# One transfer and one semaphore for each unit of a weight stream, in place of one for each pair of units

### What is the reference?

```python
mod = silu(c) @ w_ada + b_ada                  # shift, scale, gate (and the same for c_ctx)
h = rmsnorm(x) * (1 + scale) + shift           # the same for ctx
z = h @ w_in + b_in                            # 2048 x 9792: c_q, c_kv, k_pe, gates, q_s, k_s, v_s, merge gates
q_mla = rmsnorm(c_q) @ w_uq;  kv = rmsnorm(c_kv) @ w_ukv
a = dense_attention(q_mla, kv, k_pe) * silu(gate_a)        # latent + context keys
b = windowed_attention(q_s, k_s, v_s, sink) * silu(gate_b) # |i-j| <= 128, + context keys
y = sigmoid(mg_a) * (a @ w_ba) + sigmoid(mg_b) * (b @ w_bb)
out = rmsnorm(x + gate * (y @ w_out)) * final_g
```

### What was edited?

Each unit gets a semaphore of its own and a transfer of its own, of 128 rows of 4 KB. A unit's transfer is begun when the unit that lay in the same place is used, whatever the state of its neighbour. Places in memory, the order of the stream and the source's layout stay. TensorE and ScalarE wait for the unit's own semaphore.

```diff
-        raw_full = [sem(f"raw_full{s}") for s in range(SLOTS)]
+        raw_full = [sem(f"raw_full{s}") for s in range(2 * SLOTS)]
...
         @block.sync
         def _(sp):
+            def wait_free(g, half):
+
+                if HELD_BY[g] is not None:
+                    v = 2 * HELD_BY[g] + half
+                    if is_kv(v):
+                        wait_split(sp, v)
+                    if STREAM[v][0] != "ksv":
+                        sp.wait_ge(w_used, PLAIN_NO[v] + 1)
+
             def load(g):
 
                 s = SLOT_OF[g]
-                if HELD_BY[g] is not None:
-                    for v in (2 * HELD_BY[g], 2 * HELD_BY[g] + 1):
-                        if is_kv(v):
-                            wait_split(sp, v)
-                        if STREAM[v][0] != "ksv":
-                            sp.wait_ge(w_used, PLAIN_NO[v] + 1)
-                elif g in GROW:
+                if g in GROW:
                     sp.wait_ge(*{"scores": (mla_s, PAIRS), "values": (mla_lat, RT), "out": (tb_full, TB_NO["mla_out", 0] + 1)}[GROW[g][1]])
-                dst = raw[:, 2 * s:2 * s + 2, :] if s < RAWS // 2 else raw_more[s - RAWS // 2][:, :, :]
-                sp.dma_start(dst, ins["stream"][g]).then_inc(raw_full[s], 16)
+                for v in range(2):
+                    wait_free(g, v)
+                    sp.dma_start(unit(2 * g + v), ins["stream"][g][:, v, :]).then_inc(raw_full[2 * s + v], 16)
...
             def wait_raw(u):
-                pe.wait_ge(raw_full[SLOT_OF[u // 2]], 16 * FILL_NO[u // 2])
+                pe.wait_ge(raw_full[2 * SLOT_OF[u // 2] + u % 2], 16 * FILL_NO[u // 2])
...
             def split_hi(u):
-                act.wait_ge(raw_full[SLOT_OF[u // 2]], 16 * FILL_NO[u // 2])
+                act.wait_ge(raw_full[2 * SLOT_OF[u // 2] + u % 2], 16 * FILL_NO[u // 2])
```

### What does the profiler show before the change?

The page is one execution under the profiler, slowest core; times in us unless marked ns, Lnnn a source line. Parts: engine busy times, 40 slices in busy tenths (PEclk is TensorE's granted clock), DMA queues, the critical chain, the costliest instruction groups (busy, mean ns, idle before and its releaser), DMA issues.

```text
span 567.1 us, 9118 instructions; the slowest of 8 cores (563.8 to 567.1 us)
## 1 busy us (share of the span) xinstructions
PE 493.2 (87%) x3110; PEld 276.0 (49%) x3110; DVE 282.9 (50%) x485; ACT 143.2 (25%) x260; POOL 20.2 (4%) x20
## 2 busy tenths in 40 slices
PE   1579999999999999999988898899999998676662
PEld 0246676666766776544544333466546642222110
DVE  1054454636374776368676757353470327462222
ACT  1143140404323121132336473222240100001001
POOL 0021010101101010000000000000000000000000
PEclk9999999999999999999999998999999999999997
DMA  7999999999999998996999999998999999999981
GB/s 201 330 339 336 345 330 317 321 295 334 334 334 341 340 314 242 315 283 231 293 307 309 311 300 318 346 333 264 316 329 339 343 335 307 324 342 341 346 297 39
DMA packets 25771, 174.70 MB, mean 308 GB/s; under 512 B 3136, under 2 KB 3584, under 8 KB 6016
## 3 DMA queue, kind: packets, MB, share of 16 engines
q1 hardware_dynamic: 24000, 166.65, 88.5%
q10 hardware_dynamic: 1728, 7.47, 4.8%
HBM read 173.59 MB, written 0.52 MB: 307 GB/s over the span
## 4 chain that ended last, share of the span: by engine, by line
PE 61%; DMA 19%; SPq 6%; DVE 4%; issue 4%; ACT 3%; POOL 0%; ACTq 0%; DVEq 0%; POOLq 0%
PE ps L610 15%; PE ps L667 12%; DMA raw_more<-in_stream 10%; PE ps L656 9%; DMA raw<-in_stream 9%; PE ps L579 7%; SPq L532 6%; PE ps L730 3%; PE ps L719 3%; PE ps L662 2%; PE ps L744 2%; PE ps L842 1%; PE ps L822 1%; PE ps L627 1%; PE ps L702 1%
## 5 line engine op out<-in xcount | busy, mean ns | idle before, releaser
L610 PE MATMUL ps<-raw,own 128*64 128x512 f32 x448 | 110.8, 613 | 3.8 <-DVE zT L1099 2.0
L579 PE MATMUL ps<-raw,small 128*2 128x256 f32 x768 | 56.9, 399 | 17.7 <-DMA raw<-in_stream 17.7
L667 PE MATMUL ps<-w,hi 128*128 128x512 f32 x192 | 62.5, 407 | 0.2 <-issue 0.2
L656 PE MATMUL ps<-hi,w 128*128 128x290 f32 x256 | 57.1, 315 | 4.6 <-POOL w L560 4.0
L656 PEld LDWEIGHTS ps<-hi,w 128*128 128x128 f32 x256 | 41.5, 193 | 20.8 <-issue 20.8
L610 PEld LDWEIGHTS ps<-raw,own 128*64 128x64 f32 x448 | 27.4, 136 | 46.2 <-issue 43.6
L903 ACT COPY ada_rows<-ps 128x256 f32<-128x256 f32 x24 | 8.9, 372 | 147.4 <-PE ps L579 147.4
L667 PEld LDWEIGHTS ps<-w,hi 128*128 128x128 f32 x192 | 34.2, 188 | 17.7 <-issue 11.4
L656 PE MATMUL ps<-lo,w 128*128 128x290 f32 x128 | 38.5, 301 | 0.0
L667 PE MATMUL ps<-w,lo 128*128 128x512 f32 x96 | 37.7, 393 | 0.0
L1234 DVE TENSOR_TENSOR ckv<-ps,ckv 128x1024 f32<-128x1024 f32 x21 | 25.7, 1222 | 21.9 <-PE ps L667 21.9
(11 more groups left out here) (269 smaller groups left out, 725.9 us busy)
## 6 DMA issues: line engine op xcount, KB each, us to landing
raw<-in_stream SPq DMA_DIRECT2D x128, 1024.0 KB, 12.9
raw_more<-in_stream SPq DMA_DIRECT2D x23, 1024.0 KB, 31.6
x<-in_x SPq DMA_DIRECT2D x8, 772.0 KB, 14.2
w_uk<-in_w_uk ACTq DMA_DIRECT2D x1, 2048.0 KB, 15.6
w_uv<-in_w_uv ACTq DMA_DIRECT2D x1, 2048.0 KB, 15.6
bias_bc<-in_bias_bc ACTq DMA_DIRECT2D x15, 128.0 KB, 7.7
blob<-in_blob SPq DMA_DIRECT2D x1, 640.0 KB, 14.6
kpe_raw<-in_w_kpe SPq DMA_DIRECT2D x1, 512.0 KB, 16.3
```

Source lines behind the costliest of these rows:

```text
L579: ins_ = mm(ps[32 * k:32 * k + 2, bank, 0:MC], silu_c[:, 4 * a + k, :], unit(u)[:, k * MC:k * MC + MC], start=a == 0, stop=a == 3)
L610: ins_ = mm(ps[row:row + OWN, bank, :], tokens[:, k, :], unit(u)[:, k % 2 * N:k % 2 * N + N], start=k < 2, stop=k >= 2 * UNITS_OF[kind, c] ...
L656: ins_ = mm(ps[:, b + half, 0:HALF], wk[:, w_part, col:col + P], h[x_part][:, rows], start=kk == 0 and n == 0, stop=kk == 1 and n == 2)
L667: ins_ = mm(ps[:, b + t, :], h[x_part][:, rows], wk[:, w_part, kk * N:kk * N + N], start=kk == 0 and n == 0, stop=kk == 1 and n == 2)
```

### What were the times without the change?

| | |
|---|---|
| time, median of 3 runs | 571.46 us (571.24 to 597.49) |
| the profiled execution: time, span of its slowest core | 568.69 us, 567.1 us |
| TensorE matmul busy | 493.2 us (87%) |
| VectorE, ScalarE, GpSimd busy | 50%, 25%, 4% |
| bytes moved, mean rate | 174.70 MB, 308 GB/s |
| SyncE's queue, waits for TensorE ahead of a stream load | 338.9 us in 199 waits |
| TensorE, waits for a stream load | 43.3 us in 32 waits |
| the chain that ended last | PE 61%, DMA 19%, SyncE's queue 6%, DVE 4% |

### What was expected?

Bytes were taken to set the end, TensorE the stretch from 227 to 283 us. 571.5 us less 2.6 (1.6 and 1.0) plus 0.5 gave 569.4; expected 569.0 us, 8 times in 10 between 563.0 and 575.0.

### Faster or slower?

New time over old: 1.0277, so slower.

| | before | after |
|---|---|---|
| time, median of 4 runs each | 571.54 us | 586.88 us |
| ratio | | 1.0277, 95% interval 1.0251 to 1.0303 |
| span of the slowest core | 567.1 us (core 4) | 585.1 us (core 2) |

A forecast was written before the change was run, and what follows sets the result against it.

The forecast's parts named there:

- That bytes set the end: From 397 us on: DMA engines busy the whole time at 327 to 332 GB/s, TensorE waiting for units; same bytes after.
- The price of the smaller rows: Whole stream: 4 KB rows cost little that shows; 0.5 us put on all costs, including 151 more transfers and completion packets.
- The rival: Packet cost not hidden behind memory: 20 ns for each of 19,328 added packets, 24 us, 595 us; over 2% slower 0.08.
- The idle time in the middle: From 227 to 283 us, DMA share 0.84, 9 us idle; loads running ahead by one unit gain 1.6 us once.
- The 1.0 us at the end: Last pair's eight matmuls take 1.94 us after landing; with units, half run while the second unit arrives, saving 1.0 us.

### Why was the prediction wrong?

The prediction was 569.0 us, no change; measured were 586.88 us, 2.8% more, outside the range of 563 to 575 us. (Its own sum gave 569.4 us: 571.5, less 1.6 us for loads that run ahead and 1.0 us at the end, plus 0.5 us for smaller rows and more transfers.)

**The main cause** is the place of the rows in HBM. The stream is stored in pairs, one row of 8 KB holding 4 KB of the first unit and 4 KB of the second. A transfer of a pair read these rows whole. A transfer of one unit reads 4 KB out of every 8 KB, so its 128 rows lie at a pitch of 8 KB. With the changed kernel as it is, but its units contiguous in HBM, the time was 567.5 us against 567.9 us of the kernel before, ratio 0.9998 (0.9988 to 1.0008); with the rows 12 KB apart in place of 8 it was 0.9993 (0.998 to 1.0006). The number and the size of the transfers, their semaphores, their waits and their 4 KB rows are the same in all three. Only the place of the rows in HBM differs; contiguous rows and rows 12 KB apart are at the time of the kernel before, and rows 8 KB apart are not. So the pitch of 8 KB carries the whole loss. The three were not measured side by side but each against the kernel before on its own chip. With the 8 KB pitch and the two transfers of a pair begun together, on the chip of the contiguous units, the ratio was 1.0315 (1.0282 to 1.0349).

**How it shows in the trace.** The view by windows, from 28 to 57 us, of the kernel before (core 4), of after (core 2), and of the changed kernel with contiguous units (core 6):

```profile
28.00:57.00 29.00, 24.74 (x192) 16.48 (x184) 14.97 (x26) 11.85 (x21) 5.83 (x4) 1.00 1.00 337
```

```profile
28.00:57.00 29.00, 24.75 (x187) 16.52 (x188) 13.63 (x25) 9.56 (x17) 5.82 (x4) 0.78 0.99 294
```

```profile
28.00:57.00 29.00, 24.73 (x192) 16.72 (x187) 15.37 (x25) 11.83 (x20) 5.83 (x4) 1.00 1.01 335
```

The last two columns are to be read together: the DMA share is full in all three, and the rate falls from 337 to 294 GB/s and comes back to 335. The granted clock of 0.78 in the second line is of that core alone (core 4 has 1.00 and 297 GB/s in the same stretch), so it isn't the cause. Over the whole kernel, rate times length of each window up to 550 us gives 173.8 MB before and 168.1 MB after. The 5.7 MB that are missing take some 17.2 us at 330 GB/s, and the stream's last load landed 17.65 us later. Of these 5.7 MB, 1.8 are missing in the first 57 us and 2.3 from 397 to 454 us.

**That bytes set the end** was right, and it is why a loss of rate turned into time almost one for one.

**The price of the smaller rows** was set by packet size alone. From 8 to 24 us, with 251 packets of 2 to 8 KB among 821, the rate was 325 GB/s; from 460 to 500 us, with none, it was 321. On size that reading was good: with contiguous units and the pair's two loads begun together, the kernel took 0.15% or 0.9 us longer than before. With the 1.0 us that units win at the end (below), smaller rows and 151 more transfers cost by this estimate some 1.9 us, where 0.5 us was forecast: a small miss beside the one that counts. But those two rows of the profile say nothing of rows that skip half of what they pass in HBM, and the diff's source, the index of one unit within a pair, said that the new transfers do so. This is the step that failed: a term was missing from the sum, the price of the access pattern on the HBM side. It was put at nothing, within 0.5 us for all the costs of the new transfers, and it was 15 to 18 us (15.3 between the medians, 18.0 between the spans of the profiled executions).

**The rival** named for the slow side, 20 ns more for each added row packet and 24 us in all, had the size but not the cause. The stream's queue took 8,528 less 8,030 us of engine time more for 21,744 more packets, 23 ns each. With contiguous units the same 21,744 packets took 8,142 less 8,030, 112 us more, 5 ns each. So most of the 23 ns did not come from a packet's being small but from where the rows lay. These are figures of the slowest core of one execution each. Slower by over 2% had been given a chance of 0.08.

**The idle time in the middle** did shrink: the DMA share from 227 to 283 us rose from 0.84 to 0.92. In the changed kernel a part of that is only the slower packets, since the rate rose by no more than 281 to 287 GB/s. What the earlier start does by itself shows with contiguous units, and one stretch earlier. From 170 to 227 us, the kernel before (core 4), contiguous units with the earlier start (core 6) and without it (core 2):

```profile
170.00:227.00 57.00, 56.49 (x458) 38.68 (x457) 36.16 (x54) 12.99 (x23) 4.51 (x4) 1.00 0.94 309
```

```profile
170.00:227.00 57.00, 56.49 (x457) 38.64 (x458) 36.16 (x54) 13.01 (x23) 4.52 (x4) 1.00 0.97 323
```

```profile
170.00:227.00 57.00, 56.49 (x457) 38.68 (x456) 36.14 (x54) 12.99 (x23) 4.51 (x4) 1.00 0.96 308
```

The loads run ahead there by 14 GB/s for 57 us, 0.8 MB, while TensorE does the same work. From 227 to 283 us, where the forecast looked for it, the rate with contiguous units and the earlier start is 271 GB/s, below the 281 of before, as would be if those bytes had come already. In time the earlier start was likely worth about 1.0 us (ratio 0.9998 with it, 1.0015 without), where 1.6 us was forecast.

**The 1.0 us at the end** is there, and in these two executions no time came of it. The DMA view from 552 to 557 us in 40 slices of 0.125 us, of the kernel before, and of the changed one with contiguous units:

```profile
GB/s 66 0 0 66 0 66 0 0 66 0 66 0 0 66 0 0 0 0 0 0 0 0 0 0 0 0 0 0 0 0 0 0 0 0 0 0 0 0 0 0
```

```profile
GB/s 98 98 66 66 98 66 98 66 66 98 66 66 66 0 66 66 66 33 0 33 33 33 33 0 0 0 0 0 0 0 0 0 0 0 0 0 0 0 0 0
```

And the end of the chain with contiguous units:

```profile
554.07 0.24 issue
554.31 1.08 PE ps L614 x4
555.39 0.12 issue
555.51 1.09 PE ps L614 x4
...
556.76 0.68 DVE y_add L1431
```

The last packet ended near 553.75 us with whole pairs and near 554.9 us with units; the first vector operation behind it began at 556.66 and 556.76 us. So the way from the last byte to the vector engine fell from 2.9 to 1.9 us, the 1.0 us of the forecast: four of the eight matmuls ran while the last unit came in. But the last byte itself came 1.1 us later. Both rows also show how a stream ends: for the last 1.75 and 2.9 us no slice has more than 98 GB/s, where the stream ran at some 330.

With the pitch of 8 KB taken out, the sum of the prediction comes out as nothing: 1.0 and 1.0 us won, some 1.9 us paid, measured 0.9998. The three terms are estimates of this size, and only their total is measured well.

**What stays open.** Why a pitch of 8 KB is slow isn't shown. That the rows of one transfer then fall on one half of the memory's places is my reading of the two runs that cured it, and no run looked inside. Nor is it shown why the two transfers of a pair, begun one right after the other, don't even this out (ratio 1.0315), or why one transfer of 256 rows 4.5 KB apart took 1.2% longer. In that kernel the stream's packets took 0.887 x 16 x 573.4 = 8,138 us of engine time, no more than with contiguous units (8,142), so its loss is not one of packet time.

The Trainium skill, page "DMA: Bandwidth & Descriptors", section "Latency and other measured facts", reports slow copies for row pitches that are large powers of two, holds it for an inference that the streams meet on the same HBM channels, and names padding by a few KiB or a contiguous layout as cures. Both cures worked here, at 0.9993 and 0.9998. The pitches that it lists begin at 512 KiB, and no run here had those; here it was 8 KB, with rows of 4 KB.

### What carries over to other kernels?

When a transfer is split, look at what each part reads in HBM, and not only at sizes and counts: if the parts interleave in HBM, try to store them part by part, or to put a pad into the pitch. Here rows of 4 KB were slow at a pitch of 8 KB and not at 12 KB; other pitches and row sizes have to be measured. In the profile the slow access pattern showed as a full DMA share with a lower rate. Where the stream of bytes set the end, finer transfers had little to give (an estimated 2 us of 568, all of it paid back), while 1% of rate was worth some 5 us (5.7 of 173.8 MB, 3.3%, came to 17 us).

### What did the runs show of the hardware that was not expected?

- Reading 4 KB out of every 8 KB with all eight cores cost 2.8% of the whole time, and 4 KB out of every 12 KB cost nothing (ratios 1.0277 and 0.9993).
- The loss isn't even over the cores. From 28 to 57 us of after, cores 0, 2, 4 and 7 had 294 to 302 GB/s and cores 1, 3, 5 and 6 had 329 to 333; before, all eight had 335 to 342. From 397 to 454 us all eight lost, to 292 to 320 GB/s from 330 to 333.
- A pair's load split into two transfers of 64 partitions, with rows of 8 KB kept, made the kernel 31% slower (ratio 1.3092).
- For each packet added, rows of 4 KB in place of 8 KB took 5 ns more engine time with contiguous units, and 23 ns at the pitch of 8 KB.
